# Transposes of the narrow expert items moved to the overflow banks, and a new order of VectorE and ScalarE at an item's end

### What does this kernel compute?

```python
def expert_block(args):
    xb, e = args
    hp = xb @ w1[e] + b1[e]                       # 1024 -> 2048
    x_glu = jnp.minimum(hp[:, ::2], SWIGLU_LIMIT)
    x_lin = jnp.clip(hp[:, 1::2], -SWIGLU_LIMIT, SWIGLU_LIMIT)
    act = x_glu * jax.nn.sigmoid(SWIGLU_ALPHA * x_glu) * (x_lin + 1)
    return act @ w2[e] + b2[e]                    # 1024 -> 1024

y = jnp.zeros((t, d), h.dtype).at[tok].add(y_assign)    # weighted by the gates
```

### What was edited?

In narrow items the first half of the next rows goes to `pV[0]`, the second to `pT[1]`, the overflow rows to `pV[1]`, and both halves of the activation to `pT[0]`. TensorE drops its waits for the low parts of the next rows there, and the wait for the low part of activation A stands behind the row transposes instead of ahead of them. VectorE makes the low part of unit 10 behind the last gate and the next rows, no longer ahead of them; ScalarE and VectorE take activation B ahead of the overflow rows, and ScalarE takes it ahead of unit 0 of the next item. At the start of the part, rows and overflow rows are split between the units 0, 1 and 2, and unit 1 is loaded ahead of the wait for the first rows. Wide items keep their banks and order.

```diff
+        def turned(wide):
+            if wide:
+                return {"A": pT[0], "B": pT[1], "x0": pT[0], "x1": pT[1], "over": pT[0]}
+            return {"A": pT[0], "B": pT[0], "x0": pV[0], "x1": pT[1], "over": pV[1]}
...
             load_b1(e, 0)
-            for u in range(1, 4):
+            load_unit(e, 1)
+            sp.wait_ge(added[0], 16)
+            sp.sem_inc(sp_turn, 1)
+            for u in range(2, 4):
                 load_unit(e, u)
             pairs, rest = number_of_pairs(sp), number_of_rest_items(sp)
-            sp.wait_ge(added[0], 16)
-            sp.sem_inc(sp_turn, 1)
             load_next(1, False)
...
@@ TensorE, item @@
                     if c == 3:
                         if then_wide:
                             o_dve.wait(pe, "lo_B", i)
-                        if rest:
-                            ox_dve.wait(pe, "over", pairs)
                         e_dve.wait(pe, "act_A", n)
-                        turn_act(n, "A", 0)
+                        turn_act(n, "A", to["A"])
...
                 pe.wait_ge(gathered[0], 16 * n + 16)
-                e_dve.wait(pe, "lo_A", n)
-                turn_x(0, 0)
+                if wide:
+                    e_dve.wait(pe, "lo_A", n)
+                if then_wide:
+                    o_dve.wait(pe, "y1", i)
+                turn_x(0, to["x0"])
                 if wide:
                     o_dve.wait(pe, "lo_A", i)
                 else:
                     e_dve.wait(pe, "lo_B", n, back=1)
-                turn_x(1, 1)
+                turn_x(1, to["x1"])
+                if not wide:
+                    e_dve.wait(pe, "lo_A", n)
                 e_act.wait(pe, "y", n, back=1)
                 token(8, n)
                 if then_wide:
                     pe.wait_ge(gathered[1], 16 * i + 16)
-                    x_dve.wait(pe, "x0", n + 1)
                     pe.sem_inc(pe_turn, 1)
-                    turn_over_x(0)
-                x_dve.wait(pe, "x1", n + 1)
+                    turn_over_x(to["over"])
+                if wide:
+                    x_dve.wait(pe, "x1", n + 1)
                 e_dve.wait(pe, "act_B", n)
-                turn_act(n, "B", 1)
+                turn_act(n, "B", to["B"])
                 main_pe.mark(token(9, n), "yA")
...
@@ ScalarE, item @@
                 gate("B", n)
-                take_x(0, 0, n + 1)
-                take_x(1, 1, n + 1)
+                take_x(0, to["x0"], n + 1)
+                take_x(1, to["x1"], n + 1)
+                if wide:
+                    hi_part(0, n + 1, mine)
+                    over_gate("B", i)
+                else:
+                    hi_part(11, n, mine)
+                take_act("B", to["B"], n)
+                if then_wide:
+                    take_over_x(to["over"], i + 1)
                 if not wide:
-                    hi_part(11, n, mine)
-                hi_part(0, n + 1, mine)
-                if then_wide:
-                    take_over_x(0, i + 1)
-                if wide:
-                    over_gate("B", i)
-                take_act("B", 1, n)
+                    hi_part(0, n + 1, mine)
                 hi_part(1, n + 1, mine)
...
@@ VectorE, item @@
                 if wide:
                     lo_part(10, n)
-                    take_act("A", 0, n)
+                take_act("A", to["A"], n)
+                if wide:
                     lo_part(11, n)
-                else:
-                    take_act("A", 0, n)
-                    lo_part(10, n)
 
                 take_hidden(3, n)
                 if wide:
                     take_over_act("A", 1, i)
                 main_gated("B", n)
-                take_x(0, 0, n + 1)
-                take_x(1, 1, n + 1)
+                take_x(0, to["x0"], n + 1)
+                take_x(1, to["x1"], n + 1)
                 if wide:
                     take_over(3, i)
                     lo_part(0, n + 1)
+                    over_gated("B", i)
+                else:
+                    lo_part(10, n)
+                take_act("B", to["B"], n)
                 if then_wide:
-                    take_over_x(0, i + 1)
-                if wide:
-                    over_gated("B", i)
-                take_act("B", 1, n)
+                    take_over_x(to["over"], i + 1)
                 if not wide:
                     lo_part(11, n)
                     lo_part(0, n + 1)
...
@@ VectorE, start (ScalarE alike) @@
+            to = turned(True)
             lo_part(0, 0)
+            take_x(0, to["x0"], 0)
+            take_x(1, to["x1"], 0)
             lo_part(1, 0)
-            take_x(0, 0, 0)
-            take_x(1, 1, 0)
+            take_over_x(to["over"], 0)
             lo_part(2, 0)
             lo_part(3, 0)
-            take_over_x(0, 0)
```

More of the change, by code:

```diff
@@ L2213, in turn_act @@
                     at = 128 * j + (512 if part == "B" else 0)
-                    last = pe.transpose(pT[bank][:, P * j:P * j + P], act_y[:, at:at + P], ident)
+                    last = pe.transpose(bank[:, P * j:P * j + P], act_y[:, at:at + P], ident)
                 turn_pe.mark(last, part)
@@ L2224, in turn_x @@
                 for k in range(4):
-                    last = pe.transpose(pT[bank][:, P * k:P * k + P], rows[:, 512 * half + P * k:512 * half + P * k + P], ident)
+                    last = pe.transpose(bank[:, P * k:P * k + P], rows[:, 512 * half + P * k:512 * half + P * k + P], ident)
                 x_pe.mark(last, f"x{half}")
@@ L2229, in turn_over_x @@
                 for k in range(KD):
-                    last = pe.transpose(pT[bank][:, OVER * k:OVER * k + OVER], over_rows[:, P * k:P * k + P], ident[0:OVER, 0:OVER])
+                    last = pe.transpose(bank[:, OVER * k:OVER * k + OVER], over_rows[:, P * k:P * k + P], ident[0:OVER, 0:OVER])
                 ox_pe.mark(last, "over")
@@ L2240, in _ @@
             pe.sem_inc(pe_turn, 1)
-            turn_over_x(0)
+            turn_over_x(to["over"])
             pe.wait_ge(made_ready, 16)
             def item(n, i, wide, then_wide, slot):
-                rest = not wide and not then_wide
+                rest, to = not wide and not then_wide, turned(wide)
                 if rest:
@@ L2332, in take_x @@
                 x_pe.wait(act, f"x{half}", n)
-                x_act.mark(act.copy(x_hi[:, 4 * half:4 * half + 4, :].rearrange("p k w -> p (k w)"), pT[bank][:]), f"x{half}")
+                x_act.mark(act.copy(x_hi[:, 4 * half:4 * half + 4, :].rearrange("p k w -> p (k w)"), bank[:]), f"x{half}")
             def take_over_x(bank, n):
                 ox_pe.wait(act, "over", n)
-                ox_act.mark(act.copy(x_over[:, :, 0:OVER], pT[bank][:].rearrange("p (k w) -> p k w", w=OVER)), "over")
+                ox_act.mark(act.copy(x_over[:, :, 0:OVER], bank[:].rearrange("p (k w) -> p k w", w=OVER)), "over")
             def take_low(c, n):
@@ L2356, in take_act @@
                 turn_pe.wait(act, part, n)
-                e_act.mark(act.copy(act_hi[:, ACTS[part], :].rearrange("p k w -> p (k w)"), pT[bank][:]), f"hi_{part}")
+                e_act.mark(act.copy(act_hi[:, ACTS[part], :].rearrange("p k w -> p (k w)"), bank[:]), f"hi_{part}")
             def take_over_act(part, bank, n):
@@ L2365, in item @@
                 others = (over_pe, i, 0) if then_wide else (main_pe, n, 1)
+                to = turned(wide)
                 act.activation(first_sigmoid[:], first_sigmoid[:], ACT.Sigmoid)
@@ L2459, in take_x @@
                 x_act.wait(dve, f"x{half}", n)
-                x_dve.mark(dve.tensor_tensor(x_lo[:, k, :].rearrange("p k w -> p (k w)"), pT[bank][:],
+                x_dve.mark(dve.tensor_tensor(x_lo[:, k, :].rearrange("p k w -> p (k w)"), bank[:],
                                              x_hi[:, k, :].rearrange("p k w -> p (k w)").bitcast(F32), ALU.subtract), f"x{half}")
@@ L2464, in take_over_x @@
                 ox_act.wait(dve, "over", n)
-                ox_dve.mark(dve.tensor_tensor(x_over[:, :, OVER:P], pT[bank][:].rearrange("p (k w) -> p k w", w=OVER),
+                ox_dve.mark(dve.tensor_tensor(x_over[:, :, OVER:P], bank[:].rearrange("p (k w) -> p k w", w=OVER),
                                               x_over[:, :, 0:OVER].bitcast(F32), ALU.subtract), "over")
@@ L2515, in take_act @@
                 k = ACTS[part]
-                e_dve.mark(dve.tensor_tensor(act_lo[:, k, :].rearrange("p k w -> p (k w)"), pT[bank][:],
+                e_dve.mark(dve.tensor_tensor(act_lo[:, k, :].rearrange("p k w -> p (k w)"), bank[:],
                                              act_hi[:, k, :].rearrange("p k w -> p (k w)").bitcast(F32), ALU.subtract), f"lo_{part}")
```

### Where does the old version spend its time?

One profiled execution on the slowest core, in us unless ns is written; L12 is line 12 of the kernel. 1 busy time (PEld: TensorE's weight loads), 2 busy tenths in 40 slices (PEclk: granted clock), 3 DMA queues, 4 the chain that ended last, 5 costly groups with the idle time before them and its releaser, 6 DMA issues. The chain is left out here.

```text
span 2728.6 us, 40386 instructions
## 1 busy us (share of the span) xinstructions
PE 2516.7 (92%) x13022; PEld 2067.6 (76%) x13022; DVE 1883.3 (69%) x2412; ACT 1350.5 (49%) x1717; POOL 362.5 (13%) x282
## 2 busy tenths in 40 slices
PE   7999799999997949999999999999999999999992
PEld 7888688888885737778778778778778778777771
DVE  4683355555556667777877877877887877887884
ACT  4452233333334205665665665565665665565663
POOL 1110111111112220110110111011011011011010
PEclk9999899999998969999999999999999999999996
DMA  4222200000004228877878877877977887887876
GB/s 124 66 86 85 69 16 15 15 15 15 15 4 133 92 96 289 286 263 273 286 245 279 299 246 256 311 251 251 318 254 237 312 265 238 288 268 253 284 267 247
DMA packets 233339, 519.34 MB, mean 190 GB/s; under 512 B 30048, under 2 KB 32352, under 8 KB 233296
## 3 DMA queue, kind: packets, MB, share of 16 engines
q1 hardware_dynamic: 216384, 475.06, 49.6%
q0 software_dynamic: 15040, 39.90, 6.2%
q10 hardware_dynamic: 1872, 3.83, 0.4%
HBM read 485.63 MB, written 43.32 MB: 194 GB/s over the span
## 5 line engine op out<-in xcount | busy, mean ns | idle before, releaser
L2455 DVE TENSOR_TENSOR w_lo<-raw,w_hi 128x2048 fp32r<-128x2048 f32 x400 | 899.8, 2287 | 166.1 <-ACT w_hi L2329 166.1
L2329 ACT CAST w_hi<-raw 128x2048 fp32r<-128x2048 f32 x400 | 744.5, 1907 | 37.6 <-DMA raw<-in_w 36.6
L2169 PE MATMUL eH<-w_hi,x_hi 128*128 128x512 f32 x1056 | 420.5, 398 | 0.0
L2170 PE MATMUL eH<-w_lo,x_hi 128*128 128x512 f32 x1056 | 420.4, 398 | 0.0
L2171 PE MATMUL eH<-w_hi,x_lo 128*128 128x512 f32 x1056 | 415.8, 394 | 0.0
L2133 POOL DMA_INDIRECT y<-act_y,main_places x33 | 61.6, 1865 | 1386.3 <-ACT act_y L2413 1058.6
L2169 PEld LDWEIGHTS eH<-w_hi,x_hi 128*128 128x128 f32 x1056 | 199.0, 188 | 48.1
L2171 PEld LDWEIGHTS eH<-w_hi,x_lo 128*128 128x128 f32 x1056 | 198.8, 188 | 48.0
L2170 PEld LDWEIGHTS eH<-w_lo,x_hi 128*128 128x128 f32 x1056 | 199.1, 189 | 45.3
L2169 PE MATMUL eY<-w_hi,act_hi 128*128 128x512 f32 x528 | 218.7, 414 | 7.6 <-DVE act_lo L2516 7.6
L2171 PE MATMUL eY<-w_hi,act_lo 128*128 128x512 f32 x528 | 208.9, 396 | 0.0
(11 more groups left out here) (426 smaller groups left out, 4572.5 us busy)
## 6 DMA issues: line engine op xcount, KB each, us to landing
raw<-in_w SPq DMA_DIRECT2D x402, 1024.0 KB, 6.9
const_sb<-in_w_in SPq DMA_DIRECT2D x32, 256.0 KB, 2.7
gdn_in<-gdn_o POOLq DMA_DIRECT2D x12, 512.0 KB, 3.8
gdn_o<-in_x SPq DMA_DIRECT2D x8, 512.0 KB, 3.8
x<-in_x SPq DMA_DIRECT2D x8, 512.0 KB, 4.0
h_rows<-h SPq DMA_DIRECT2D x8, 512.0 KB, 2.7
y<-x SPq DMA_DIRECT2D x8, 512.0 KB, 3.5
y_in<-y SPq DMA_DIRECT2D x8, 512.0 KB, 7.4
```

The lines of the kernel that those rows point to most:

```text
L2169: pe.matmul(out, hi, w_hi[s][:, at:at + 512], start=start, stop=False)
L2170: pe.matmul(out, hi, w_lo[s][:, at:at + 512], start=False, stop=False)
L2329: hi_act.mark(act.copy(w_hi[u % SPLIT][:], raw[u % RAW][:]), f"u{u}")
L2455: lo_dve.mark(dve.tensor_tensor(w_lo[u % SPLIT][:], raw[u % RAW][:], w_hi[u % SPLIT][:].bitcast(F32), ALU.subtract), f"u{u}")
```

### How fast was the old version?

| | |
|---|---|
| median of 3 runs | 2728.09 us (2726.51 to 2729.94) |
| the profiled execution | 2730.44 us, its span 2728.6 us |
| busy, whole span | TensorE 92%, VectorE 69%, ScalarE 49% |
| stretch 1300 to 2600 us, all expert pairs | TensorE 1273.0 us busy, VectorE 1021.3, ScalarE 788.1, granted clock 1.00 |
| same stretch, DMA engines | 0.80 busy, 271 GB/s |
| one low part of a unit (VectorE) | 2.29 us, 400 of them |
| one high part of a unit (ScalarE) | 1.91 us, 400 of them |

### Faster or slower?

Change in run time: -1.7%.

The changed kernel takes 2680.83 us (median; 2679.53 to 2681.88) against 2728.61 us of the kernel before, a ratio of 0.9825 with a 95% interval of 0.9808 to 0.9842.

The account below looks back on a forecast made before the run. TensorE was taken to bound the expert part; three waits of 2.1 us per pair, times 16 is 33 us, plus 1 us at the start, gave 2728 - 34 = 2694 us, 8 in 10 between 2689 and 2709 us.

Parts of the forecast that it names:

- TensorE sets the time of the expert part: Expert part: TensorE busy for 1273 of 1300 us at granted clock 1.00, with weights arriving in time.
- three waits at the end of a narrow item: Second half of a narrow item: TensorE's waits of 1.21, 0.40 and 0.47 us per pair all go.
- the end of activation B's low part: End of a narrow item: activation B's low part ends near 1826.6, TensorE asks for it near 1827.5.
- The way to a slower kernel: Following wide item: unit 4's load starts 3.7 us later and reaches TensorE, 26 us more, 2754 us; held unlikely.
- the size of the waits: Narrow items: removing the three waits saves 1.21 + 0.40 + 0.47 = 2.1 us per pair, times 16 is 33 us.
- the start, put at 1 us: Start of the expert part: splitting rows ahead of unit 1 may give 1 us more.
- the overflow transpose waits because it shares a bank with the next rows: End of a narrow item: 1.21 us per pair waiting for VectorE's low part of the next rows; own bank removes it.
- a short wait on a unit: TensorE in the expert part: part of the gain may come back so, as VectorE's margins are near 1 us.

### Why was the prediction right in direction and too small?

What was right. The prediction held that TensorE sets the time of the expert part, that three waits at the end of a narrow item were nearly all of its idle time (1.21, 0.40 and 0.47 us per pair), that all three would go, and that no new one would come. After the change TensorE is busy for 1300 of 1300 us where it was 1273, and the only wait left is 2.1 us in the last item. It put the end of activation B's low part 0.9 us ahead of the moment when TensorE asks for it; in the item looked at it was 1.0 us. The way to a slower kernel that it named, a late load of unit 4 that reaches TensorE, didn't come: the wide items take 60.79 us with and without the change.

Main cause of the measured outcome: narrow items take 37.06 us and no longer 39.64, 16 x 2.58 = 41.3 of the 50.0 us between the two spans. Most of it comes from the new order on VectorE and ScalarE. With that order alone, on the old banks, a narrow item takes 37.68 us, 1.96 us less than before; with the new banks alone, in the old order, it takes 39.65 us or, where the clock falls behind a longer wait, 41.19 us. The last 0.62 us come from the wait for activation A's low part, which with a bank of its own for the rows may stand behind their transposes: with that wait alone put back a narrow item takes 37.74 us.

Step that failed first: the size of the waits. The sum took each wait for the idle time it shows, 1.21 + 0.40 + 0.47 = 2.08 us; the item became 2.58 us shorter. A product of 512 columns is shown as 0.39 to 0.40 us long but the next starts after 0.23 us; when TensorE has to wait, that overlap of 0.16 us is lost and isn't shown as idle. What the three waits cost is read from how much later TensorE comes to the same operation, counted from the item's start (1795.70 before, 1770.19 after). Kernel before, then kernel after (timeline):

```profile
1820.85 0.48 PE L2169 MATMUL eY<-w_hi,act_hi 128*128 128x512 f32 x1
...
1823.51 0.39 PE L2171 MATMUL eY<-w_hi,act_lo 128*128 128x512 f32 x1
1825.10 0.68 PE L2230 MATMUL eT<-ident_e,over_rows 64*128 64x64 f32 x8 [1.21 <-DVE x_lo L2460]
...
1829.98 0.39 PE L2170 MATMUL eY<-w_lo,act_hi 128*128 128x512 f32 x1
```

```profile
1794.73 0.48 PE L2176 MATMUL eY<-w_hi,act_hi 128*128 128x512 f32 x1
...
1797.40 0.39 PE L2178 MATMUL eY<-w_hi,act_lo 128*128 128x512 f32 x1
1797.72 0.71 PE L2237 MATMUL eV<-ident_e,over_rows 64*128 64x64 f32 x8
...
1801.89 0.39 PE L2177 MATMUL eY<-w_lo,act_hi 128*128 128x512 f32 x1
```

| up to | later by, us | the wait costs | shown idle |
|---|---|---|---|
| unit 8, behind the row transposes | 0.61 | 0.61 | 0.40 |
| the overflow transposes | 1.87 | 1.26 | 1.21 |
| the second product of unit 10 | 2.58 | 0.71 | 0.47 |

So the waits cost 0.21, 0.05 and 0.24 us more than they show, 0.5 us per pair, 8 us of the total. At the overflow transposes hardly anything is added: they start 0.32 us behind the start of the product ahead even where nothing is waited for (1797.40 to 1797.72), so there was little overlap to lose. With the wait for activation A's low part put back alone, 0.48 us of shown idle time cost 0.68 us. The Trainium skill says of the overlap, on the page TensorE: Matmul & The Clock Gate, under Step-by-step: what each phase is for, that the drain of one matmul overlaps the fill of the next and that back-to-back ones therefore cost less than an isolated one. The trace agrees, with 0.23 us from start to start against 0.39 us shown.

Step that failed second: the start, put at 1 us. It brings 5.9 us by the trace, and with the old start put back alone the kernel took 2685.4 us, 4.5 us more (6.0 by the spans). What counts is that the second unit hadn't arrived: ScalarE and VectorE sat idle until it came, 4.14 and 3.67 us, and took the rows behind it, VectorE from 1027.37 us, though TensorE had turned them by 1022.04 us. The order of the loads, which the change alters too, brought the second unit no sooner (14.41 to 15.09 us into the part with the new order, 14.47 and 14.80 us with the old).

A step that was right by its number and wrong in its reason: the overflow transpose waits because it shares a bank with the next rows, and with a bank of its own that wait goes. It goes, but it isn't the bank that brings the time. With banks of its own and the old order the 1.21 us turned into 0.47 us ahead of activation B's transposes and 1.78 us ahead of unit 10, and the way from activation A's transposes to unit 10 stayed at 13.44 us. With the shared bank and the new order the wait was gone. TensorE was waiting behind work that wasn't needed yet: VectorE's 2.28 us for unit 10's low part ahead of the last gate (done at 1822.15 us, needed at 1829.65), and, for activation B, ScalarE's high part of the next item's unit 0, about 1.9 us. The bank only set the place where it waited. How the gain divides between the orders of the two engines stays open, since no kernel with one of them alone was timed.

The rest, 2.7 us, was not forecast. In the first wide item (0.5 us) TensorE ran its first 5.7 us at a granted clock of 0.50 before, and its first 4.7 us after. Behind the last item's start (1.2 us) TensorE's idle time in that item fell from 3.2 to 2.1 us. The parts ahead of the experts (1.0 us) the change doesn't touch; they differ by as much among the other kernels.

The range leaned upward, for a short wait on a unit to come back. None came back, and what the sum had left out lay on the other side.

### What carries over to other kernels?

When an engine waits for a shared buffer, look at what the engine that should free it is doing at that moment: work that is needed later and stands ahead of the freeing step on that engine was the cause here, and another buffer only moved the wait to the next thing in the same chain. Count a wait in a dense TensorE stream as its shown idle time plus the overlap that is lost around it: here 0.20 to 0.24 us where it stood between a 128x512 product and the operation that would have overlapped it, and 0.05 us where that operation started late anyway. At the start of a stage, take what has already arrived ahead of what is still being loaded.

### What did the runs show of the hardware?

In the kernel with the new banks and the old order, TensorE's granted clock fell in 11 of 16 narrow items, each time behind a wait of about 1.8 us that followed one of 0.5 us within 6 us; products then started 0.43 us apart instead of 0.23, from 1829.38 to 1832.37 us in the item shown, and the item took 1.54 us longer. In the 5 other narrow items, with the same work and the same order, the time was that of the kernel before, 39.65 us. In the kernel before, whose three waits were 0.40, 1.21 and 0.47 us in the same stretch, no narrow item of a pair differed from the others by more than 0.03 us. The Trainium skill (TensorE: Matmul & The Clock Gate, What's actually happening) names two levels of the clock, 1.2 and 2.4 GHz; the trace agrees in that products start either 0.43 or 0.23 us apart, with a granted clock of 0.50 from 1829.38 to 1832.37 us. So a wait shown as 1.78 us cost 1.54 us more in these items.
